# Windowed attention: the softmax denominators multiply ones with the sum of a step's two key blocks

**Profile.** How to read it: one execution, slowest core, us unless ns; L and a number is a source line. 1 busy time by engine, 2 the same in 40 slices (tenths; PEclk the granted TensorE clock), 3 DMA queues, 4 the chain that set the end, 5 groups by cost and what they waited for, 6 DMA issues and landing times.

```text
span 1284.4 us, 23701 instructions; the slowest of 8 cores (1279.7 to 1284.4 us)
## 1 busy us (share of the span) xinstructions
PE 1220.4 (95%) x8606; PEld 658.2 (51%) x8606; DVE 562.7 (44%) x947; ACT 558.7 (43%) x1143; POOL 93.6 (7%) x126
## 2 busy tenths in 40 slices
PE   2899999999999999999999999999999999999994
PEld 1565674554464455445544444456655555554442
DVE  3564442135424622561356455532245454555236
ACT  6565434145416631661453334421137364766222
POOL 0000010001000100010001111100000000000001
PEclk9999999999999999999999999999999999999997
DMA  8978684552855574485539999738644456546978
GB/s 250 192 155 148 130 110 97 66 64 85 132 67 66 142 123 62 85 169 78 64 102 190 188 183 187 140 52 132 82 56 76 58 67 93 66 75 128 152 141 276
DMA packets 110776, 151.90 MB, mean 118 GB/s; under 512 B 5448, under 2 KB 84872, under 8 KB 108440
## 3 DMA queue, kind: packets, MB, share of 16 engines
q0 software_dynamic: 84016, 88.65, 47.6%
q1 hardware_dynamic: 26360, 61.60, 17.7%
q10 hardware_dynamic: 288, 0.14, 0.0%
HBM read 193.58 MB, written 29.10 MB: 173 GB/s over the span
## 4 chain that ended last, share of the span: by engine, by line
PE 88%; DMA 4%; ACT 3%; issue 2%; DVE 1%; DVEq 0%; SPq 0%; POOL 0%; ACTq 0%; POOLq 0%
PE ps L344 28%; PE ps L702 17%; PE ps L520 9%; PE ps L647 7%; PE ps L439 3%; PE ps L407 3%; ACT arena L792 3%; PE ps L737 2%; PE ps L451 2%; DMA sb_wbuf<-w_in_a 2%; DMA arena<-xw 2%; PE ps L357 2%; PE ps L345 2%; PE ps L667 2%; PE ps L715 1%
## 5 line engine op out<-in xcount | busy, mean ns | idle before, releaser
L1116 DVE TENSOR_TENSOR arena<-ps,arena 128x512 f32<-128x512 f32 (+8 forms) x344 | 193.6, 569 | 483.1 <-PE ps L521 151.2
L344 PE MATMUL ps<-sb_wbuf,arena 128*128 128x512 bf16 (+1 forms) x1710 | 388.1, 379 | 0.0
L792 ACT ACTIVATE arena<-arena 128x512 bf16<-128x512 f32 (+9 forms) x363 | 263.8, 750 | 276.7 <-DVE arena L1116 209.2
L792 ACT ACTIVATE arena<-ps 128x512 bf16<-128x512 f32 (+9 forms) x343 | 176.4, 553 | 334.5 <-PE ps L345 105.4
L344 PEld LDWEIGHTS ps<-sb_wbuf,arena 128*128 128x128 bf16 (+1 forms) x1710 | 163.4, 98 | 199.6 <-issue 11.0
L702 PE MATMUL ps<-arena,sb_wbuf 128*128 128x384 bf16 (+1 forms) x1440 | 230.0, 313 | 0.0
L702 PEld LDWEIGHTS ps<-arena,sb_wbuf 128*128 128x128 bf16 x1440 | 138.4, 98 | 83.0 <-issue 12.0
L520 PE MATMUL ps<-arena,sb_wbuf 128*128 128x384 bf16 (+1 forms) x720 | 128.1, 330 | 0.0
L1116 DVE TENSOR_TENSOR arena<-ps,sb_gvec 128x512 bf16<-128x512 bf16 (+4 forms) x142 | 105.0, 777 | 46.8 <-PE ps L358 30.1
L1116 DVE TENSOR_TENSOR arena<-arena 128x1024 bf16<-128x1024 bf16 (+3 forms) x120 | 72.8, 613 | 62.5 <-ACT arena L792 58.5
L647 PE MATMUL ps<-sb_wbuf,arena 128*128 128x512 bf16 x432 | 99.1, 379 | 0.0
(11 more groups left out here) (114 smaller groups left out, 836.4 us busy)
## 6 DMA issues: line engine op xcount, KB each, us to landing
sb_wbuf<-w_in_a POOLq DMA_DIRECT2D x26, 1024.0 KB, 18.4
arena<-xw SPq DMA_DIRECT2D x16, 1024.0 KB, 11.2
sb_wbuf<-w_in_b POOLq DMA_DIRECT2D x16, 1024.0 KB, 15.9
arena<-xw SPq DMA_DIRECT2D x36, 256.0 KB, 8.6
sb_wbuf<-w_in_a POOLq DMA_DIRECT2D x16, 512.0 KB, 21.2
arena<-st_in SPq DMA_DIRECT2D x16, 512.0 KB, 14.2
ssamp<-arena SPq DMA_DIRECT2D x16, 512.0 KB, 3.1
sb_wbuf<-w_out_a POOLq DMA_DIRECT2D x8, 1024.0 KB, 20.7
```

Source lines behind the costliest of these rows:

```text
L344: e.matmul(psum[b][:T, 0:nco], lhsT=xTt[:, k, c0:c0 + T], rhs=wt[:, k, wc:wc + nco], start=k == 0, stop=False)
L792: return e.activation(out=out, in_=in_, func=func, **kw)
L1116: return e.tensor_tensor(out=out, in0=in0, in1=in1, op=op)
```

**Timings so far.**

| | us |
|---|---|
| time, median of three runs | 1286.34 |
| time, lowest | 1284.73 |
| span of the profiled execution, slowest core | 1284.4 |
| spans of the 8 cores in it | 1279.7 to 1284.4 |
| TensorE busy with products | 1220.4 (95%) |
| TensorE weight loads (beside products) | 658.2 (51%) |
| VectorE busy | 562.7 (44%) |
| ScalarE busy | 558.7 (43%) |

**Reference program.**

```python
def sink_attention(q, k, v, qpos, kpos, sinks):
    ...
    s = jnp.einsum('bnqkgd,bnskd->bkgnqs', qg, k) * (HD ** -0.5)
    dist = qpos[:, :, None] - kpos[:, None, :]
    allowed = (dist >= 0) & (dist <= WINDOW) & (kpos >= 0)[:, None, :]
    s = jnp.where(allowed, s - slopes * dist, -jnp.inf)
    ...
    p = jnp.exp(s - m)
    denom = jnp.sum(p, axis=-1, keepdims=True) + jnp.exp(sink - m)
    o = jnp.einsum('bkgnqs,bnskd->bnqkgd', p / denom, v)

def swa_layer(...):
    ...
    o = o.astype(h.dtype) * jax.nn.silu(z)
    return h + o @ w_out
```

**Patch.** In steps 1 to 7 of each group, VectorE adds the two key blocks of the masked exponentials (1024 elements in each of 128 partitions) into `psm`, which lies in the buffer of a mask that only the first layer uses. `PV` then makes two products with ones, out of `psm`, where it made four. Each waits for the sum, and the sum of a step waits until the products with ones of the step before are done. Steps 0 and 8 stay as they were.

```diff
+        psm = maskc[:, 0:1024].rearrange("p (a b) -> p a b", b=512)
...
                 for bank, name, nm in ((6, "o", "pvo"), (7, "d", "pvd")):
                     b = take(bank, nm, g, s)
-                    if s < 8:
+                    if bank == 7 and 0 < s < 8:
+                        e.wait_ge(*at("psm", g, s))
+                        for half in range(2):
+                            mm = e.matmul(psum[b][64 * half:64 * half + 64, :], lhsT=ones[:, 0, :], rhs=psm[:, half, :],
+                                          start=True, stop=True, tile_position=(0, 64 * half))
+                    elif s < 8:
                         for bi in range(2):
...
                     us = list(STEPS[g][s])
                     if us:
                         EV(*us.pop(0))
+                    if 0 < s < 8:
+                        if s > 1 or g:
+                            e.wait_ge(*at("pvd", g, s - 1))
+                        for bi in range(2):
+                            e.wait_ge(*at("pm", g, s, bi))
+                        p = pT[(9 * g + s) % 2]
+                        tt(psm, p[:, 0:2, :], p[:, 2:4, :], ALU.add).then_inc(*done("psm", g, s))
                     if s:
                         OZ(g, s - 1)
```

**After the run.** The kernel needs nearly the same time, 0.4% less.

The kernel with the change takes 1280.42 us (median of six runs, 1279.24 to 1323.27). Its ratio to the kernel before is 0.996 with a 95% interval of 0.9945 to 0.9974: about 5 us of 1286 less, and within 2%. Of the kernel before three of six runs, and of this one a single run, were slow ones (1.7% or more above the fastest of the same kernel), so the median of before over those six (1296.38 us) says little, and the ratio, which leaves the slow runs out, is the number to go by.

The account below looks back on a forecast made before the run. TensorE was taken to bound the attention: one pass of 0.23 us saved in 28 steps, 6.4 us, taken as 6 us for extra waits, with sums in VectorE's idle time, gave 1280.3 us, range 1276.5 to 1285.

Parts of the forecast that it names:

- TensorE bounds the attention: Last quarter of the attention: TensorE busy 58.56 of 60 us at full clock, VectorE 37.05, ScalarE 42.58.
- the two halves run side by side: Products with ones: one has the length of a projection's, so halves overlap and the change removes one pass of two.
- The size of the pass: Products with ones, 28 steps: 0.23 us by half of 0.46, up to 0.27 by half of 0.53.
- The allowance for the extra wait: Products with ones: waiting for the sum may cost a few hundredths of a microsecond each; 6.4 us taken as 6.
- the sum therefore fits in the idle time and is some 2 us early: Group 3, tightest steps: sum of about 0.66 us fits VectorE's 1.06 us idle, before products with ones at 1155.48.
- the sum of 6.4 less an allowance of 0.4: Attention, whole gain: 28 x 0.23 is 6.4 us, taken as 6 us for the extra wait.
- the gain reaches the end: Behind the attention: nothing waits for another engine, so the gain of 6 us should reach the kernel's end.
- The other side: All 28 steps: TensorE waits a whole 0.66 us sum, 18.5 less 6.4 us, ending at 1298; over 2% slower: 0.01.

**Why the time came out near the forecast, and which step of the prediction failed.**

Forecast were 1280.3 us, a gain of 6 us. Measured are 1280.42 us and a ratio of 0.996 (0.9945 to 0.9974), which on 1286.34 us is a gain of 5.1 us (3.3 to 7.1) and would end at 1281.2 us; that the two times agree to 0.1 us is partly luck. The main cause of the gain is the one forecast. Two products with ones, for the even and the odd heads, run side by side in one pass of TensorE; the change removes one pass of two in each of 28 steps, 0.21 us a step and 5.9 us in all, and TensorE is what the attention runs at. What the prediction did not see is that TensorE already waited once for VectorE, 1.4 us, and that this wait grew to 2.2 us and took 0.8 us of the 5.9 back.

- That TensorE bounds the attention was right, but for that one wait. From its first to its last product with the values the attention took 241.8 to 241.9 us before and 236.8 to 236.9 us after on seven of the eight cores, 5.0 us less. With two products with ones, out of the first key block alone, and no sum it took 5.4 us less than before, and with the sums and all four products 0.3 us more.
- That the two halves run side by side, so that the change removes one pass of two, was argued from lengths and is now shown: with the products of one half left out, as many as the change removes, the step was as long as before (0.53 us for two products as for four), and the time 0.9992 of it (0.9983 to 1.0002). The Trainium skill, "TensorE: Matmul & The Clock Gate", in its part on packing small matmuls, says that small products placed at different positions of the array run concurrently in it; the two times of 0.53 us in this trace agree.
- The size of the pass was put at 0.23 to 0.27 us and measured 0.21 us: four products with ones held TensorE for 0.53 us, and two hold it for 0.32 us. Halving the 0.46 us of the four products with the values was too much: two passes of 0.21 us leave about 0.04 us of it that belongs to no pass. What stays beside the products with ones is 0.11 us with one pass and with two. The Trainium skill, "TensorEngine Tiling (Array Packing)", section "Key Properties", says that a change of the tiling mode drains the engine; each step has such a change ahead of the products with the values and one behind those with ones, and that it is what stays is not shown by a run.
- The allowance for the extra wait, a few hundredths of a microsecond per step, was not needed: with all the sums and their waits, and only the one sum of the next point moved out of the way, the attention took 236.6 us, and without any sum or wait for one 236.5 us.
- The step that failed is "the sum therefore fits in the idle time and is some 2 us early", with group 3 named as the tightest place, and with it the gain, which had no term for a wait that TensorE already had. In group 3 it holds: the sum is 1.7 us early there. The tight place is step 6 of group 2, where TensorE waited 1.4 us for VectorE before the change, behind ScalarE's SiLU of the next group's gate. There the sum is early enough for the products that read it and late for others: it stands ahead of the multiplication of step 5's output, which frees the bank (6) that the products with the values write next. The wait grew from 1.4 to 2.2 us. With that one sum placed behind the multiplication it was 1.85 us, and with no sum at all 1.87 us. So 0.4 us comes of the sum's place, and 0.4 us of TensorE arriving earlier by two saved passes, at a wait whose end does not move with them.
- So the sum of 6.4 less an allowance of 0.4 should have read 5.9 (28 times 0.21) less 0.8 (the one wait), 5.1 us. The forecast gain was too large by 0.5 us for the pass and 0.8 us for the wait, and too small by the 0.4 us of the allowance, which nothing needed. So the misses cancelled in part, and 0.9 us stayed.
- That the gain reaches the end was right: behind the last product with the values the eight cores took 110.7 to 113.9 us before and 110.7 to 112.5 us after.
- The other side, a wait of a whole sum in each of 28 steps, did not come: with the sums and the four products of before the kernel took 1.0007 (0.9998 to 1.0016) of the time.

**What to carry to other kernels.**

Where products fill half of the array and run in pairs, count passes: here a product left out of each pair saved nothing (0.53 us either way), and a pair left out saved one pass (0.21 us). Work given to an idle engine should be laid beside the waits that the busy engine already has, however few: here the two passes saved ahead of such a wait were given back there (0.4 us), and an instruction put before the one that ends it made it longer (0.4 us), though its own reader was never late. Behind that instruction the same work cost at most 0.1 us in the whole attention.

**What the hardware showed that was not expected.**

On core 0, which set the span of the profiled execution, the attention took 238.6 us and not 236.9. Its stretches and TensorE's timeline around the one wait of TensorE for VectorE, in step 6 of group 2:

```profile
core 0: us, PE busy (x) PEld busy (x) DVE busy (x) ACT busy (x) POOL busy (x), PEclk, DMA share, GB/s
...
1112.00:1114.00 2.00, 1.17 (x9) 0.66 (x10) 1.90 (x4) 1.52 (x4) 0.00 (x0) 1.00 1.13 187
1114.00:1116.00 2.00, 2.00 (x9) 1.00 (x8) 1.03 (x2) 1.61 (x5) 0.00 (x0) 0.56 0.11 20
1116.00:1118.00 2.00, 2.00 (x9) 1.01 (x8) 0.00 (x0) 0.00 (x0) 0.00 (x0) 0.59 0.00 0
1118.00:1120.00 2.00, 2.00 (x14) 1.18 (x13) 1.76 (x3) 0.00 (x0) 0.00 (x0) 1.00 0.00 0
```

```profile
1112.83 0.62 PE L743 MATMUL ps<-arena 128*64 128x512 bf16 x4 [2.22 <-DVE arena L1122]
...
1113.61 4.29 PE L703 MATMUL ps<-arena,sb_wbuf 128*128 128x384 bf16 x15
...
1117.90 2.60 PE L703 MATMUL ps<-arena,sb_wbuf 128*128 128x384 bf16 x15
```

Soon after the wait of 2.22 us the granted clock fell from 1.00 to 0.56 and 0.59 in two stretches of 2 us, near the lower of its two levels (1.2 of 2.4 GHz), while TensorE was busy throughout. A unit whose 15 products take 2.60 us took 4.29 us, 1.7 us more, which is what this core lost. The traces have two kernels with that wait of 2.2 us, 16 cores, and this is the only core whose attention shows such a fall; on the 40 cores of the five kernels in which the wait is 1.4 to 1.9 us none does. So the lengthened wait may also have cost a core some of its clock, but one case doesn't show that it was the wait.
